# A decoder layer on eight cores: two projections and their norms by two parts of the columns, and other orders of the work in the mixers and the weight ring

## The edit

The output projection of the attention and the last call of the down projection go over their output chunks twice: first with blocks 0 and 2 (part 0), then with block 1 (part 1). Sums, statistics, multiplication, addition and cast exist by parts (`..._part`), and part 0's are placed between the operations of part 1's residual. The second part of the attention's projection takes the chunks 8 to 15 first. The first gate and up chunks of the feed-forward part begin with block 0 alone, and the full-precision scaling of `RT` for norm 2 goes between ScalarE's work on the gate chunks. The last projection's weights lie in eight slots instead of three. The output is stored by parts. Ahead of this, the small loads of the sample inputs move behind the first two loads of the pooling history, `w_pool` moves to the front of the mixers, the sample states behind the first scan, and the back transposes ahead of the within part; the ring's loads start with two slots that are free before the GLU, and the value projections are spread over the output and key projections. In every norm VectorE's addition follows two chunks behind the multiplication instead of one.

```diff
+PARTS = ((0, 2), (1,))
+ORD2 = (tuple(range(16)), tuple(range(8, 16)) + tuple(range(8)))
+ORD3 = (tuple(range(16)), tuple(range(16)))
...
             sp.e.dma_start(out=es0[:, 0:15], in_=self.poolT[m]).then_inc(*sp.dma("es%d" % (m % 2), m))
+            if m == 1:
+                self.sp_uus(sp)
...
     def act_states(self, en, q):
         SP = self.SP[q % 2]
-        en.wait_ge("spb", 0)
-        copy(en, self.SBF[q % 3][:, :, :, 65:81], self.SPB[:, :, 4 * q:4 * q + 4, :]).then_inc(*en.sig("sbs", q))
-        if q == 1:
-            en.wait_ge("hs", 0)
         if q >= 2:
             en.wait_ge("sbf", q - 2)
+            en.wait_ge("hs", q - 2)
...
+    def act_sample_states(self, en, q):
+        en.wait_ge("spb", 0)
+        copy(en, self.SBF[q % 3][:, :, :, 65:81], self.SPB[:, :, 4 * q:4 * q + 4, :]).then_inc(*en.sig("sbs", q))
...
+    def dve_samples_end(self, dve, q):
+        H = self.HS[:, :, 4 * q:4 * q + 4]
+        tt(dve, H, H, self.SP[q % 2][:, :, :, 128:K1], ALU.add).then_inc(*dve.sig("hs", q))
...
     def pe_mix(self, pe):
+        self.pe_w_pool(pe)
         for it in range(11):
             if it < 8:
                 self.pe_turn(pe, it)
                 self.pe_coef(pe, it)
-                if it == 0:
-                    self.pe_w_pool(pe)
                 self.pe_states(pe, it)
+            if it >= 3:
+                self.pe_back(pe, it - 3)
             if 2 <= it < 10:
                 self.pe_within(pe, it - 2)
                 self.pe_outputs(pe, it - 2)
-            if it >= 3:
-                self.pe_back(pe, it - 3)
...
     def act_mix(self, en):
+        self.act_w_pool(en)
         for it in range(10):
             if it < 8:
                 self.act_turn(en, it)
                 self.act_coef(en, it)
-                if it == 0:
-                    self.act_w_pool(en)
                 self.act_states(en, it)
+            if 1 <= it < 9:
+                self.act_sample_states(en, it - 1)
             if it >= 2:
                 self.act_within(en, it - 2)
                 self.act_outputs(en, it - 2)
...
         for it in range(11):
             if 1 <= it < 9:
                 self.dve_scan(dve, it - 1)
+                if it == 1:
+                    self.dve_samples(dve)
+                self.dve_samples_end(dve, it - 1)
+            if it >= 3:
+                self.dve_back(dve, it - 3)
             if 2 <= it < 10:
                 self.dve_within(dve, it - 2)
-            if it >= 3:
-                self.dve_back(dve, it - 3)
...
-    RING = ([(t, i) for i in range(8) for t in ("wo", "wk")] + [("wv", i) for i in range(4)] + [("wq", i) for i in range(4)]
-            + [("wv", 4), ("wv", 5), ("wq", 4), ("wv", 6), ("wv", 7), ("wq", 5), ("wq", 6), ("wq", 7)])
+    RING = ([(t, j) for i in range(8) for t, j in (("wo", i), ("wk", i), ("wv", i - 2)) if j >= 0] + [("wv", 6), ("wv", 7)]
+            + [("wq", i) for i in range(8)])
...
-            free = ("gl", 7) if n < 2 else ("y", (15, 1))
-        self.wload(pool, n % 4, (tag, i), src[i], KC, 256, free)
+        free = self.used_up(*self.RING[n - 4]) if n >= 4 else (("y", (15, 1)), ("y", (15, 1)), ("gl", 3), ("gl", 7))[n]
+        self.wload(pool, self.ring(tag, i), (tag, i), src[i], KC, 256, free)
...
     def pool_ring(self, pool):
-        pool.wait_ge("zte", (7, 1))
-        pool.wait_ge("bT", 23)
-        pool.e.dma_start(out=self.MT, in_=self.memT_d, max_dma_last_dim=8192).then_inc(*pool.dma("mt", 0))
...
-        for i in range(5, 8):
-            self.pool_ring_load(pool, "wq", i)
+        for n, (t, i) in enumerate(self.RING):
+            self.pool_ring_load(pool, t, i)
+            if n == 1:
+                pool.e.dma_start(out=self.MT, in_=self.memT_d, max_dma_last_dim=8192).then_inc(*pool.dma("mt", 0))
+            if n == 3:
+                pool.wait_ge("rot", 7)
+                pool.e.dma_start(out=self.ONES, in_=self.ones_d).then_inc(*pool.dma("ones", 0))
...
+    def dve_res_part(self, dve, t, p, mo):
+        for b in PARTS[p]:
+            c0, c1 = self.blk(t, b)
+            R = self.RT[:, mo, c0:c1]
+            if t == "2":
+                dve.wait_ge("lnh", ("1", mo))
+                dve.wait_ge("wo2", (mo, b))
+                stt(dve, R, R, ALPHA, self.bank_of["wo2", (mo, b)][:, 0:c1 - c0], ALU.mult, ALU.add).then_inc(*dve.sig("res", ("2", mo, b)))
+            else:
+                dve.wait_ge("dnr", (3, mo, 2))
+                dve.wait_ge("dn", (4, mo, p))
+                tt(dve, R, R, self.bank_of["dn", (4, mo, b)][:, 0:c1 - c0], ALU.add).then_inc(*dve.sig("res", ("3", mo, b)))
...
+    def pe_ln_part(self, pe, t, p):
+        S1, S2, SQ = self.sums(t)
+        pe.wait_ge("lns2", (t, p, 15))
+        for b in PARTS[p]:
+            c0, c1 = self.blk(t, b)
+            w = c1 - c0
+            p1 = self.bank(pe, "ln1", (t, b), [("lnv", (t, b))])
+            p2 = self.bank(pe, "ln2", (t, b), [("lnv", (t, b))])
+            pe.e.matmul(p1[:, 0:w], self.ONES, S1[:, c0:c1], start=True, stop=True)
+            pe.e.matmul(p2[:, 0:w], self.ONES, S2[:, c0:c1], start=True, stop=True).then_inc(*pe.sig("lns", (t, b)))
...
+    def dve_ln_parts(self, dve, t, order):
+        for k, mo in enumerate(order[0]):
+            self.dve_res_part(dve, t, 0, mo)
+            self.dve_sum_part(dve, t, 0, k, mo)
+        self.dve_sq_part(dve, t, 0, 15)
+        for k, mo in enumerate(order[1]):
+            self.dve_res_part(dve, t, 1, mo)
+            if k >= 2:
+                self.dve_mul_part(dve, t, 0, k - 2)
+            self.dve_sum_part(dve, t, 1, k, mo)
+            if k == 0:
+                self.dve_dev_part(dve, t, 0)
+            if k == 1:
+                self.dve_shift_part(dve, t, 0)
+            if k >= 2:
+                self.dve_add_part(dve, t, 0, k - 2)
+        self.dve_sq_part(dve, t, 1, 15)
+        for kc in (14, 15):
+            self.dve_mul_part(dve, t, 0, kc)
+        for kc in (14, 15):
+            self.dve_add_part(dve, t, 0, kc)
+        self.dve_dev_part(dve, t, 1)
+        self.dve_shift_part(dve, t, 1)
+        for kc in range(KC + 2):
+            if kc < KC:
+                self.dve_mul_part(dve, t, 1, kc)
+            if kc >= 2:
+                self.dve_add_part(dve, t, 1, kc - 2)
...
+    def pe_wo2(self, pe):
+        for p in range(2):
+            for k, mo in enumerate(ORD2[p]):
+                r = self.kv_slot(mo // 2)
+                pe.wait_ge("ws%d" % r, ("wo2", mo // 2))
+                self.pe_chunk(pe, "wo2", mo, self.wslot(r, KC, 256), self.BTt, "res2", PARTS[p])
+                if p and k == 0:
+                    self.pe_ln_part(pe, "2", 0)
+    def act_wo2(self, en):
+        for k, mo in enumerate(ORD2[0]):
+            self.act_sq_part(en, "2", 0, k, mo)
+        for k, mo in enumerate(ORD2[1]):
+            self.act_sq_part(en, "2", 1, k, mo)
+            if k == 0:
+                self.act_dev_part(en, "2", 0)
+                en.wait_ge("gb2", 0)
+                en.wait_ge("gc2", 0)
+            if k >= 8:
+                en.wait_ge("wo2", (15, 1))
+                for kc in (2 * k - 16, 2 * k - 15):
+                    self.act_ln_cast(en, "2", kc, 0)
+                    self.act_ln_cast(en, "2", kc, 2)
+        self.act_dev_part(en, "2", 1)
+        self.act_ffn_first(en, 0)
+        for kc in range(KC):
+            self.act_ln_cast(en, "2", kc, 1)
+            if kc == 3:
+                self.act_ffn_first(en, 1)
...
+    def pe_gu(self, pe, f, nms, bs):
+        blk, mm = f // 2, f % 2
+        units = []
+        for nm in nms:
+            n = 2 * blk + (nm == "u")
+            pe.wait_ge("ws%d" % (n % 3), ("gu", n))
+            early = f < 2 and bs == (0,)
+            for b in bs:
+                if nm == "g":
+                    fr = [("geA", (f, 0) if early else f)] + ([("gsD", f)] if b == 2 else [])
+                else:
+                    fr = [("ueA", f) if b == 0 else ("ueD", f)]
+                units.append((nm, b, self.wslot(n % 3, KC, 256), self.bank(pe, nm, (f, b), fr)))
+        for kc in range(KC):
+            for i, (nm, b, W, ps) in enumerate(units):
+                if f < 2:
+                    pe.wait_ge("lna", ("2", kc, b))
+                c0, c1 = BLOCKS[b]
+                ins = pe.e.matmul(ps[:, 0:c1 - c0], W[:, kc, mm * 128:(mm + 1) * 128], self.AT[:, kc, c0:c1],
+                                  start=(kc == 0), stop=(kc == KC - 1))
+                if kc == KC - 1 and (i + 1 == len(units) or units[i + 1][0] != nm):
+                    ins.then_inc(*pe.sig("gu" + nm, (f, 0) if early else f))
...
             self.pe_keys(pe, i)
-        self.pe_values(pe, 0)
+            if i >= 2:
+                self.pe_values(pe, i - 2)
+        self.pe_values(pe, 6)
         self.pe_ln(pe, "1")
-        for i in range(1, 4):
-            self.pe_values(pe, i)
+        self.pe_values(pe, 7)
         need = lambda kc, b: ("lna", ("1", kc, b))
-        for b in range(3):
-            for i in range(4):
```

(201 more changed lines are left out.)

154 lines of the change are left out of this document (60 added, 94 removed).

## The computation

```python
u = x @ w_in                                    # 2048 -> 2048, half pooling, half S5
a, new_pool = pool_mixer(u[..., :1024], ...)    # causal means over 2, 4, 8, 16, then w_pool
b, re, im = ssm_mixer(u[..., 1024:], ...)       # complex diagonal scan, + skip, GELU, half-GLU
h = layer_norm(ALPHA * x + concat(a, b) @ w_out)
h = layer_norm(ALPHA * h + cross_attn(h, mk, mv, w_q, w_o))   # 4 heads, 256 memory tokens
g = h @ w_gate                                  # 2048 -> 5632
f = (silu(conv3(g)) * (h @ w_up)) @ w_down
y = layer_norm(ALPHA * h + f)
# memory keys and values (mem @ w_k, mem @ w_v) and the new states are outputs too
```

## Where the time went without the edit

| | us |
|---|---|
| time, median of 3 runs (lowest to highest) | 2335.1 (2330.97 to 2335.29) |
| profiled execution, its own time | 2327.49 |
| profiled execution, span of the slowest core | 2325.9 (cores 2300.1 to 2325.9) |
| TensorE matmul busy | 1903.7 (82%) |
| VectorE busy | 1072.5 (46%) |
| ScalarE busy | 650.5 (28%) |
| GpSimd busy | 225.4 (10%) |
| read from / written to HBM | 343.84 MB / 15.47 MB, 154 GB/s |
| TensorE's idle time before gate and up matmuls, most of it behind `AT` of norm 2 | 54.0 |

### Profiler output for the unedited kernel

How to read it: one execution, slowest core, us unless ns; L and a number is a source line. 1 busy time by engine, 2 the same in 40 slices (tenths; PEclk the granted TensorE clock), 3 DMA queues, 4 the chain that set the end, 5 groups by cost and what they waited for, 6 DMA issues and landing times.

```text
span 2325.9 us, 34976 instructions; the slowest of 8 cores (2300.1 to 2325.9 us)
## 1 busy us (share of the span) xinstructions
PE 1903.7 (82%) x12972; PEld 972.6 (42%) x12972; DVE 1072.5 (46%) x2180; ACT 650.5 (28%) x1347; POOL 225.4 (10%) x287
## 2 busy tenths in 40 slices
PE   5988445669979797669927999999999999998960
PEld 2444223335544444344413444444444444444430
DVE  8927687614473014343583333333333333332675
ACT  2111433321135254331147223113112203202113
POOL 2000565000000111110000000000000000000000
PEclk9999666679989897779968999999999999999985
DMA  9362200087681969997202444154243354253403
GB/s 167 53 102 54 37 1 1 31 209 140 123 150 23 152 108 171 167 169 126 55 1 37 74 73 75 32 98 72 49 84 72 56 91 74 48 99 59 74 10 154
DMA packets 68054, 196.08 MB, mean 84 GB/s; under 512 B 16544, under 2 KB 23712, under 8 KB 67248
## 3 DMA queue, kind: packets, MB, share of 16 engines
q0 software_dynamic: 44912, 165.70, 41.7%
q1 hardware_dynamic: 22976, 28.14, 3.9%
HBM read 343.84 MB, written 15.47 MB: 154 GB/s over the span
## 4 chain that ended last, share of the span: by engine, by line
PE 69%; DMA 12%; DVE 11%; issue 3%; ACT 2%; SPq 1%; POOL 1%; DVEq 0%; ACTq 0%; POOLq 0%
PE psb L1589 28%; PE psb L1175 16%; PE psb L1609 14%; DMA ws<-kTs 6%; PE psb L435 4%; DVE RT L111 2%; DVE RW L111 2%; DMA WIN<-w_in_s 2%; DMA ws<-w_o 2%; DVE RW L917 1%; PE psb L1099 1%; PE psb L1195 1%; ACT RT L125 1%; DMA ws<-w_q 1%; SPq L476 1%
## 5 line engine op out<-in xcount | busy, mean ns | idle before, releaser
L1589 PE MATMUL psb<-AT,ws 128*128 128x512 bf16 (+1 forms) x4224 | 661.4, 318 | 54.0 <-ACT AT L125 51.2
L1589 PEld LDWEIGHTS psb<-AT,ws 128*128 128x128 bf16 x4224 | 320.8, 98 | 393.8 <-issue 57.1
L1609 PE MATMUL psb<-ACTG,ws 128*128 128x512 bf16 (+1 forms) x2112 | 332.5, 318 | 10.9 <-DMA ws<-w_down 8.5
L1609 PEld LDWEIGHTS psb<-ACTG,ws 128*128 128x128 bf16 x2112 | 159.9, 98 | 182.8 <-issue 16.4
L130 ACT ACTIVATE GE<-psb 128x512 f32<-128x512 f32 x88 | 47.7, 594 | 485.9 <-PE psb L1589 485.9
L121 DVE SCALAR_TENSOR_TENSOR RT<-RT,psb 128x512 f32<-128x512 f32 x144 | 68.1, 528 | 210.4 <-PE psb L1175 173.1
L111 DVE TENSOR_TENSOR RT<-RT,psb 128x512 f32<-128x512 f32 (+1 forms) x192 | 90.7, 528 | 150.0 <-PE psb L1609 150.0
L121 DVE SCALAR_TENSOR_TENSOR CA<-GE,CW,CA 128x975 f32<-128x975 f32 (+3 forms) x176 | 125.9, 757 | 55.9 <-ACT CA L125 51.0
L1512 DVE TENSOR_REDUCE SM<-psb 4x1 f32<-4x256 f32 (+2 forms) x100 | 41.5, 416 | 237.5 <-PE psb L1471 236.4
L131 DVE COPY GS<-psb 128x64 f32<-128x64 f32 x44 | 9.9, 224 | 294.7 <-ACT GE L125 294.7
L1175 PE MATMUL psb<-AT,ws 128*128 128x512 bf16 (+1 forms) x768 | 127.1, 324 | 17.8 <-ACT AT L125 11.6
(11 more groups left out here) (230 smaller groups left out, 2398.8 us busy)
## 6 DMA issues: line engine op xcount, KB each, us to landing
ws<-w_gate POOLq DMA_DIRECT2D x22, 1024.0 KB, 8.1
ws<-w_up POOLq DMA_DIRECT2D x22, 1024.0 KB, 8.0
ws<-kTs POOLq DMA_DIRECT2D x16, 1024.0 KB, 34.5
ws<-vs POOLq DMA_DIRECT2D x16, 1024.0 KB, 40.1
ws<-w_down POOLq DMA_DIRECT2D x32, 512.0 KB, 5.7
RT<-xr SPq DMA_DIRECT2D x4, 2180.0 KB, 20.4
yT<-RT SPq DMA_DIRECT2D x4, 2176.0 KB, 8.1
ws<-w_out POOLq DMA_DIRECT2D x8, 1024.0 KB, 9.6
```

Source lines behind the costliest of these rows:

```text
L1589: ins = pe.e.matmul(banks[b][:, 0:c1 - c0], W[:, kc, mm * 128:(mm + 1) * 128], self.AT[:, kc, c0:c1], start=(kc == 0), stop=(kc == KC - 1))
L1609: ins = pe.e.matmul(banks[b][:, 0:c1 - c0], W[:, fl, (mo % 2) * 128:(mo % 2 + 1) * 128], A[:, fl % 8, c0:c1], start=(fl == 0), stop=(fl == ...
```

## Forecast, written ahead of the run

The prediction took TensorE's idle time in a kernel running stage after stage as what counts. Six savings sum to 137 us: 2335 - 137 = 2198, rounded to 2200 us, range 2172 to 2236.

## Timing with the edit

Change in run time: -5.9%.

| | before | after |
|---|---|---|
| time, median of 4 runs, us | 2333.13 | 2195.34 |
| ratio of the times | | 0.9406, 95% interval 0.9388 to 0.9425 |
| span of the profiled slowest core, us | 2325.9 | 2192.8 |
| TensorE / VectorE / ScalarE matmul or busy us | 1903.7 / 1072.5 / 650.5 | 1914.1 / 1085.3 / 671.3 |
| TensorE busy share | 82% | 87% |

The kernel became 138 us faster (2333.1 to 2195.3). The engines do nearly as much work as before (VectorE 13 and ScalarE 21 us more) and the core moves as many bytes: what went away is idle time of TensorE. One of the four runs of the changed kernel took 2433.4 us, with one die at a granted clock of 0.81 instead of 0.92; the ratio leaves such slow runs out.

The account below looks back on a forecast made before the run.

Parts of the forecast that it names:

- Norm 2: Between second projection and first gate chunk: only a 512-column norm stays behind the last chunk, 21 us of matmuls beside; 50 us saved.
- Norm 3: Behind the last projection: the 86 us stretch shrinks to a short tail, VectorE ending late in the second part; 46 us saved.
- Loads at the head: Ahead of the mixers: pooling history loads go first on SyncE's queue, TensorE (81 of 106 us busy) soon limits; 12 us saved.
- Mixers: Sample states, 23 us of VectorE ahead of its first scan, move behind it but are still done; 12 us saved.
- Output weights: First output weights, 16.6 us on the chain, come before the GLU ends; 12 us saved.
- The feared shortage of DMA: At the output weights: 6 MB more of value weights drawn beside 8.7 MB of residual; a starved ring costs 45 us more.
- Norm 1: At the first norm: about 5 us saved.
- Extra weight loads: Where a part is one block: 448 more loads, 98 ns each, hide behind a 226 ns matmul; 44 us if not hidden.
- worst case: Weight loads not hidden, ring starved on DMA, mixers and head gaining nothing and losing 20 us more: about 2340 us.

## Afterwards

### Why the forecast of 2200 us held, and where its terms were off

The kernel took 2195.3 us (ratio 0.9406, 0.9388 to 0.9425), 4.7 us under the forecast. The main cause is that the norms behind the attention's projection and behind the last down projection hardly stop TensorE any more. The stretches with them gave 44.2 and 38.2 of the 133.1 us that the slowest core's span lost. With projection and norm 2 whole again, and the gate chunks behind them, that stretch was as long as before (429.7 us, against 385.5 in the changed kernel); with the last projection and norm 3 whole again its stretch was 180.8 us against 149.1, so 31.7 of the 38.2 us are the split and 6.5 are left for the eight weight slots. Nearly all the rest was won ahead of the attention: 16.2 us by the mixers' orders and 33.3 us by the weight ring and the place of the value chunks, each by putting it back alone. By whole times those four kernels were 48, 33, 21 and 31 us slower than the changed one, 133 of its 138 us, good to about 6 us each.

The forecast of 137 us was the sum of six terms, and that it fits so closely is in part luck: the terms missed by 43 us in size, and the misses cancelled to 2. Below, part 0 is the first pass over the output chunks (blocks 0 and 2), part 1 the second (block 1).

- **Norm 2: 50 us forecast, 44.2 found.** The mechanism was right: only a 512-column norm is left, paced at 1.2 us a chunk by VectorE, with gate and up matmuls of block 0 beside it. Not counted were 2.8 us in which the first chunks waited for `w_gate` and 2.7 us for ScalarE's work on the gate chunk. The matmuls of block 0 ahead, forecast to fit in with 21 us, are worth 15.1 us (without them the stretch was 400.6 us).
- **Norm 3: 46 us forecast, 38.2 found.** VectorE's 3.3 us a chunk in the second part was right (the chain repeats every 3.28 us), and so was the tail. Missed was a wait of VectorE, ahead of the first residual, for the store of the convolution states. The old program has it too, but there the store landed at 2153.9 us, while TensorE, after 8.5 us of waiting for `w_down`, had the first chunk ready only at 2155.7. In the changed kernel VectorE waits 11.8 us and TensorE stands 6.3 us for it; with whole chunks and eight slots it stood 1.4 us. Two things differ: in part 0 six PSUM banks hold 3 x 576 columns, 9.2 us of matmuls, instead of 2 x 1,088, 11.4 us; and TensorE begins 2.4 us before the store is issued instead of 1.0 us behind it. Without that wait the stretch was 140.5 us, 46.8 us less than before, the forecast size. The stretch shows this; the whole time, 0.9388 against 0.9406 with overlapping intervals, doesn't alone.
- **Loads at the head: 12 us forecast, 3 found on the slowest cores, 7 by the medians of eight cores.** That SyncE's queue left the chain was right, and so was TensorE as the next limit; its size was taken from its busy share in a stretch, but the chain runs through the weight load for the pooling projection and then straight through TensorE and VectorE, which end nearly when they did (GpSimd's first `D` on the chain starts at 238.3 us instead of 240.6).
- **Mixers: 12 us forecast, 16 found** (456.5 us to the GLU with the orders back, 440.3 without). Moving the sample states saved their 23 us ahead of the first scan. Part of it is given back: from the first scan's start to the last one's it takes 158.5 us instead of 149.8, because the samples are now done in between. The middle iterations became shorter, from 23.5 to 21.5 us each. TensorE's wait for the `TDO` tiles of VectorE fell from 74.6 to 45.0 us (72.7 with the orders back), while its wait for ScalarE's `BCT` grew from 10.8 to 30.5 us (10.9 with the orders back). Which of the orders shortened the iteration was not tried.
- **Output weights: 12 us forecast, 15.8 found.** The feared shortage of DMA didn't come: the core took 172 GB/s over the projection and TensorE waited for no weights there. 2.7 us went back to a GLU that ran 34.2 instead of 31.5 us from its first to its last matmul.
- **Norm 1: 5 us forecast, 17.3 found on the slowest cores, 13.6 by the medians of eight cores.** This is the term that was off most. It took the norm's latency as fixed and counted only part of the waits for weights. What went away are TensorE's waits for value and query weights, 12.2 and 3.2 us; its wait for `AT` is 11.3 us, in fourteen small pieces, where it was 11.6 in one. In all, TensorE stood still for 14.8 us between the first output projection and the last query projection matmul, and for 30.5 before. The latency shrank too: from the last matmul of the output projection to the first of the query projection 26.0 us instead of 34.3. Before, three pairs of value chunks stood in ScalarE's program between the statistics and the first cast, and their copies waited 13.8 us for stores of the staging tiles. With the weight ring's order and the place of the value chunks put back, the store waits were 13.8 us again, the waits for value and query weights 10.2 and 4.5, and the stretch 342.0 us against 324.1. One kernel put back both the loads' order and ScalarE's, so the share of each is open.
- **Extra weight loads: there were none.** The forecast counted 448 more loads, thought that they would hide, and gave them 44 us in its worst case. The traces have one weight load for every matmul in both kernels, 12,972 of each, so going over a chunk by parts adds none. TensorE's matmul time for the second projection is 121.1 us against 122.4, and for all of the last 91.4 us against 92.1.

### What to carry to other kernels

A norm between two projections can hide behind matmuls if the projection goes over its output twice by column parts; what remains is one part's norm, and the limit can become the element-wise engine in the second part, which is to be added up per chunk before the split is sized. Splitting shrinks the work that the PSUM banks hold and starts it earlier, so a wait at the head of the consumer that cost next to nothing before can stop TensorE (1.4 us with whole chunks, 6.3 us in parts here): look through the consumer's program for them. Where an engine's in-order program mixes the critical chain with copies whose buffers wait for stores, try moving those copies, and the loads that feed them, to a stretch with slack. Before a cost is put on something that a change adds, count it in the trace: the weight loads feared here were not added.

### What the runs showed of the hardware that was not expected

A VectorE operation on two SBUF operands can take over ten times as long as usual while GpSimd works through a burst. Timeline of the changed kernel at the first scan: start us, us, engine, operation.

```profile
252.11 9.39 DVE L114 TENSOR_TENSOR RW<-RW,RW 128x512 f32<-128x512 f32 x2
252.18 4.07 POOL L114 TENSOR_TENSOR D<-COEF,CST 128x512 bf16<-128x512 f32 x4
...
259.41 1.54 POOL L114 TENSOR_TENSOR ROT<-ROT,RTMP 128x512 f32<-128x512 f32 x1
```

The two operations take 9.39 us. The first of them, from 252.11 us, takes 7.72, while GpSimd completes seven operations one behind the other; the least of its kind takes 0.68. In the kernel before the same burst fell on the sample states, where one operation took 8.25 us: moving work in the order moved the collision and didn't remove it. The Trainium skill, page "SBUF — State Buffer", section "SBUF: two separate sides", has VectorE with two SBUF inputs and GpSimd contend for one shared port pair that is held exclusively for an instruction; the trace agrees as to who collides, but the loser here stood through several GpSimd instructions and not only one, though its record begins first, 0.07 us ahead of GpSimd's here and 0.61 us in the kernel before.

The float32 matmuls with `ONES` take up to twice their time at the lower clock. A group of norm 3 in the changed kernel (count, least, median and most ns, first and last start):

```profile
L1402 PE MATMUL psb<-LNF,ONES x6: 219/630/1192, 2103.8 to 2159.8; 128*128 128x512 f32 x4, 128*128 128x64 f32 x2
```

The short ones belong to part 0, in the flow of the projection: its two pairs of 512 columns took 1.10 and 0.86 us on the chain, at a granted clock of 1.00. Part 1's two pairs at 2158.8 us took 2.04 and 1.72 us, after an idle time of 13.8 us, at a granted clock of 0.54: that is the lower of the two clock levels, 1.2 GHz. That agrees with the Trainium skill, page "TensorE: Matmul & The Clock Gate", section "Part 1: The HAM clock gate", which gives an idle array 1.2 GHz and a busy one 2.4. Part 1's pairs of norm 2, at 1131.7 us, took 1.86 and 1.72 us at a granted clock of 0.53 without a wait right before them; ahead of them TensorE's matmuls had gaps (1.6 us of work between 1128.0 and 1131.6 us).

The load of the GLU's bias landed after 9.5 us instead of 3.2, now that the ring's 1 MB weight loads run at the same time; it holds up ScalarE's first sigmoid and stands on the chain. With the weight ring and the value chunks put back as before it landed after 3.1 us (1.5 to 3.3 over the eight cores, against 7.5 to 10.5 in the changed kernel).
